# The first weight slabs of a decoder trunk in quarters, in turn with quarters of the input

**Profiler page.** One profiled execution on the slowest core, in us unless ns is written; L12 is line 12 of the kernel. 1 busy time (PEld: TensorE's weight loads), 2 busy tenths in 40 slices (PEclk: granted clock), 3 DMA queues, 4 the chain that ended last, 5 costly groups with the idle time before them and its releaser, 6 DMA issues.

```text
span 1232.1 us, 25350 instructions
## 1 busy us (share of the span) xinstructions
PE 1205.2 (98%) x9838; PEld 1189.6 (97%) x9838; DVE 925.5 (75%) x1424; ACT 606.7 (49%) x924; POOL 91.8 (7%) x106
## 2 busy tenths in 40 slices
PE   5999999999999999999999999999999999999998
PEld 5999999999999999999999999999999999998998
DVE  6897898888985644487879879988889764346763
ACT  6442655555556444545544435555555464455341
POOL 0000000000000011311120000000000000123000
PEclk9999999999999999999999999999999999999999
DMA  7665654455545654415555565555555445542362
GB/s 264 218 225 180 192 202 178 173 189 191 188 153 192 225 186 171 172 49 191 199 209 205 204 182 201 182 186 184 189 189 197 156 171 217 194 171 103 139 224 84
DMA packets 42018, 225.70 MB, mean 183 GB/s; under 512 B 6112, under 2 KB 12256, under 8 KB 17888
## 3 DMA queue, kind: packets, MB, share of 16 engines
q1 hardware_dynamic: 27936, 199.37, 45.0%
q10 hardware_dynamic: 14016, 25.42, 6.6%
HBM read 210.97 MB, written 13.81 MB: 182 GB/s over the span
## 4 chain that ended last, share of the span: by engine, by line
PE 85%; DVE 7%; DMA 3%; issue 2%; ACT 2%; ACTq 1%; DVEq 0%; SPq 0%
PE accum_all L442 26%; PE accum_all L443 25%; PE accum_all L444 25%; DMA raw<-w_in 2%; DVE wlo L996 2%; PE ps L508 2%; PE accum_all L537 1%; ACT whi L667 1%; PE accum_all L538 1%; PE accum_all L539 1%; DMA raw<-w_gate 1%; PE ps L458 1%; DVE tmp L1072 1%; ACTq L832 1%; PE ps L483 0%
## 5 line engine op out<-in xcount | busy, mean ns | idle before, releaser
L442 PE MATMUL accum_all<-a_hi,whi 128*128 128x264 f32 x2080 | 599.6, 288 | 13.7 <-DVE wlo L996 13.7
L443 PE MATMUL accum_all<-a_lo,whi 128*128 128x264 f32 x2080 | 590.4, 284 | 0.0
L444 PE MATMUL accum_all<-a_hi,wlo 128*128 128x264 f32 x2080 | 590.1, 284 | 0.0
L996 DVE TENSOR_TENSOR wlo<-raw,whi 128x2048 fp32r<-128x2048 f32 x186 | 431.4, 2321 | 192.9 <-ACT whi L667 191.1
L667 ACT ACTIVATE whi<-raw 128x2048 fp32r<-128x2048 f32 x182 | 347.5, 1911 | 168.1 <-DMA raw<-w_in 70.2
L442 PEld LDWEIGHTS accum_all<-a_hi,whi 128*128 128x128 f32 x2080 | 392.6, 189 | 20.4 <-issue 15.9
L443 PEld LDWEIGHTS accum_all<-a_lo,whi 128*128 128x128 f32 x2080 | 392.9, 189 | 0.1
L444 PEld LDWEIGHTS accum_all<-a_hi,wlo 128*128 128x128 f32 x2080 | 390.9, 188 | 0.0
L442 PE MATMUL accum_all<-b_hi,whi 128*128 128x264 f32 x672 | 190.8, 284 | 0.0
L443 PE MATMUL accum_all<-b_lo,whi 128*128 128x264 f32 x672 | 190.4, 283 | 0.0
L444 PE MATMUL accum_all<-b_hi,wlo 128*128 128x264 f32 x672 | 190.3, 283 | 0.0
(11 more groups left out here) (196 smaller groups left out, 1221.5 us busy)
## 6 DMA issues: line engine op xcount, KB each, us to landing
raw<-w_in SPq DMA_DIRECT2D x112, 1024.0 KB, 4.8
raw<-w_out SPq DMA_DIRECT2D x32, 1024.0 KB, 4.8
raw<-w_gate SPq DMA_DIRECT2D x32, 1024.0 KB, 4.8
s_new<-s_ret ACTq DMA_DIRECT2D x16, 512.0 KB, 3.6
ss_out<-s_new ACTq DMA_DIRECT2D x16, 512.0 KB, 2.9
raw<-w_pw SPq DMA_DIRECT2D x8, 1024.0 KB, 4.8
x<-x_t SPq DMA_DIRECT2D x4, 528.0 KB, 9.4
y_t<-x SPq DMA_DIRECT2D x4, 528.0 KB, 5.0
```

Of the source, the lines that this page charges most:

```text
L442: pe.matmul(accum[bank][:, 0:R], w_hi[:, w:w + P], hi, start=k == 0, stop=False)
L443: pe.matmul(accum[bank][:, 0:R], w_hi[:, w:w + P], lo, start=False, stop=False)
L444: mm = pe.matmul(accum[bank][:, 0:R], w_lo[:, w:w + P], hi, start=False, stop=k == k_tiles - 1)
L996: v.tensor_tensor(wlo[:, slot, :], raw[:, side, :], whi[:, slot, :].bitcast(F32), ALU.subtract).then_inc(s.lo_ready, 1)
```

**Starting point.**

| what | value |
|---|---|
| time, median of 3 runs | 1238.0 us (1233.59 to 1239.99) |
| the profiled execution's own time | 1233.84 us |
| its span | 1232.1 us |
| TensorE matmul busy | 1205.2 us (98%) |
| VectorE busy | 925.5 us (75%) |
| ScalarE busy | 606.7 us (49%) |
| bytes moved, mean rate | 225.70 MB, 183 GB/s |
| one transfer of a slab | 1024.0 KB |
| one quarter of x | 528.0 KB |
| `vecs`, `cst` | 336.0 KB, 424.0 KB |

**Task.**

```python
def _trunk(x, ...):
    for i in range(DEPTH):
        hn = _rms_norm(x, g_pre[i])
        m, S, buf = _mixer(hn, ...)
        ...

def _mixer(h, ...):
    z = h @ w_in                  # 2048 x 7168
    q, k, v, g_r, a, b, g_c = jnp.split(z, SPLITS, axis=-1)
    ...
```

**Patch.** The first two slabs are rounded and subtracted in quarters of 512 columns, the first one in turn with the quarters of x; the first quarter of slab 0 is a transfer of its own. ScalarE runs one tiny copy into a spare element of `small` at once. Only the 16 gain columns of layer 0 are loaded at first; the other vectors and the constants are issued behind the second slab, on SyncE's queue. TensorE waits for quarters in slabs 0 and 1. The third slab's rounding comes ahead of the squares and its subtraction ahead of their sum. The sum of x's squares on TensorE moves from tile 1 (k step 13) to tile 2 (k step 12), and the broadcast of the factor from tile 2 (k step 8) to tile 3 (k step 6), in layer 0.

The diff, without the declarations of the four new semaphores, of `spare` and of `quarter` (columns `SLAB // 4 * g` to `SLAB // 4 * (g + 1)`):

```diff
@@ -379,11 +386,20 @@
 
         for l in range(DEPTH):
             in_row = 56 * l
-            for j in range(4):
-
-                for g in {(0, 0): (0,), (0, 1): (1, 2, 3)}.get((l, j), ()):
+            if l == 0:
+                load_x(0)
+                row = P * 40
+                sp.dma_start(raw[:, 0, quarter(0)], w_in[row:row + P, quarter(0)]).then_inc(s.first_in, 16)
+                rest = slice(SLAB // 4, SLAB)
+                sp.dma_start(raw[:, 0, rest], w_in[row:row + P, rest]).then_inc(raw_in[0], 16)
+                for g in range(1, 4):
                     load_x(g)
-                load(l, S_C + j, j, w_in, P * (in_row + (40, 32)[j % 2] + j // 2), first=l == 0 and j < RAW)
+                load(0, S_C + 1, 1, w_in, P * 32, first=True)
+                sp.dma_start(vecs[:, 0, KT:VW], vecs_d[:, 0, KT:VW]).then_inc(s.vecs_in, 16)
+                sp.dma_start(vecs[:, 1, :], vecs_d[:, 1, :]).then_inc(s.vecs_in, 16)
+                sp.dma_start(cst[:, :], consts_d).then_inc(s.consts_in, 16)
+            for j in range(0 if l else 2, 4):
+                load(l, S_C + j, j, w_in, P * (in_row + (40, 32)[j % 2] + j // 2))
             with sp.Fori(1, 4) as i:
                 for j in range(4):
                     load(l, 4 * i + (S_C + j), j, w_in, P * (2 * i + (in_row + (40, 32)[j % 2] + j // 2)))
@@ -567,9 +583,19 @@
                 pe.wait_ge(s.consts_set, 1)
 
             for j in range(4):
-                gemm(l, 0, j, S_C + j, j, 0, KT, in_a,
-                     k_wait=(lambda k: pe.wait_ge(s.xin_ready, KT * l + k + 1)) if j == 0 else None,
-                     among={1: {4 if l else 13: sum_x}, 2: {2 if l else 8: lambda: stat_bcast(l, ST_X)}}.get(j, {}))
+                def as_it_comes(k):
+                    if j == 0:
+                        pe.wait_ge(s.xin_ready, KT * l + k + 1)
+                    if l == 0 and j < 2 and k % 4 == 0:
+                        if k < 12:
+                            pe.wait_ge(s.first_lo, 3 * j + k // 4 + 1)
+                        else:
+                            pe.wait_ge(s.lo_ready, j + 1)
+
+                among = {1: {4: sum_x}, 2: {2: lambda: stat_bcast(l, ST_X)}} if l else {
+                    2: {12: sum_x}, 3: {6: lambda: stat_bcast(l, ST_X)}}
+                gemm(l, 0, j, S_C + j, j, 0, KT, in_a, k_wait=as_it_comes, among=among.get(j, {}),
+                     fresh=l > 0 or j >= 2)
             with pe.Fori(1, 4) as i:
                 for j in range(4):
                     gemm(l, i, j, 4 * i + (S_C + j), j, 0, KT, in_a)
@@ -787,27 +813,46 @@
                                  scale=vec(l, V_GCN + c)).then_inc(s.silu_ready, 1)
 
         u_flat = u_buf[:, :, :].rearrange("p c r -> p (c r)")
-        act.dma_start(vecs[:, :, :], vecs_d).then_inc(s.vecs_in, 16)
-        act.dma_start(cst[:, :], consts_d).then_inc(s.consts_in, 16)
+        act.dma_start(vecs[:, 0, V_PRE:V_PRE + KT], vecs_d[:, 0, V_PRE:V_PRE + KT]).then_inc(s.gains_in, 16)
+
+        act.wait_ge(s.small_set, 1)
+        nc.scalar.activation(spare, spare, ACT.Copy)
 
         def first_hi(j):
             act.wait_ge(raw_in[j % RAW], 16 * (j // RAW + 1))
             nc.scalar.activation(whi[:, j, :], raw[:, j % RAW, :], ACT.Copy).then_inc(s.hi_ready, 1)
 
-        act.wait_ge(s.vecs_in, 16)
-        for g in range(4):
+        def part_hi(j, g):
+            if (j, g) == (0, 0):
+                act.wait_ge(s.first_in, 16)
+            else:
+                act.wait_ge(raw_in[j], 16)
+            nc.scalar.activation(whi[:, j, quarter(g)], raw[:, j, quarter(g)],
+                                 ACT.Copy).then_inc(s.first_hi if g < 3 else s.hi_ready, 1)
+
+        def first_x(g):
             act.wait_ge(s.x_in[g], 16)
             for k in range(4 * g, 4 * g + 4):
                 nc.scalar.activation(a_hi[:, k, :], x[:, k, :], ACT.Copy,
                                      scale=vec(0, V_PRE + k)).then_inc(s.xhi_ready, 1)
-            if g == 0:
-                first_hi(0)
-        first_hi(1)
+
+        act.wait_ge(s.gains_in, 16)
+        first_x(0)
+        part_hi(0, 0)
+        part_hi(0, 1)
+        part_hi(0, 2)
+        first_x(1)
+        part_hi(0, 3)
+        first_x(2)
+        first_x(3)
+        for g in range(4):
+            part_hi(1, g)
+        first_hi(2)
         for g in range(4):
             nc.scalar.activation(e_buf[:, 4 * g:4 * g + 4, :], x[:, 4 * g:4 * g + 4, :],
                                  ACT.Square).then_inc(s.sq0_ready, 1)
-        first_hi(2)
         first_hi(3)
+        act.wait_ge(s.vecs_in, 32)
 
         for l in range(DEPTH):
             last = l == DEPTH - 1
@@ -1225,20 +1270,38 @@
         v.memset(r_t[:, 3:4], 0.0).then_inc(acc_free[3], 1)
         v.memset(r_t[:, 4:5], 0.0).then_inc(s.msq_used, 2)
         dve.wait_ge(s.gc_ready, 1)
-        dve.wait_ge(s.vecs_in, 16)
-        for g in range(4):
+        dve.wait_ge(s.gains_in, 16)
+
+        def part_lo(j, g):
+            if g < 3:
+                dve.wait_ge(s.first_hi, 3 * j + g + 1)
+            else:
+                dve.wait_ge(s.hi_ready, j + 1)
+            v.tensor_tensor(wlo[:, j, quarter(g)], raw[:, j, quarter(g)], whi[:, j, quarter(g)].bitcast(F32),
+                            ALU.subtract).then_inc(s.first_lo if g < 3 else s.lo_ready, 1)
+
+        def first_x_lo(g):
             for k in range(4 * g, 4 * g + 4):
                 x_lo(0, k)
-            if g == 0:
-                lo(0, 0, 0)
-        lo(0, 0, 1)
+
+        first_x_lo(0)
+        part_lo(0, 0)
+        part_lo(0, 1)
+        part_lo(0, 2)
+        first_x_lo(1)
+        part_lo(0, 3)
+        first_x_lo(2)
+        first_x_lo(3)
+        for g in range(4):
+            part_lo(1, g)
+        lo(0, 0, 2)
         for g in range(1, 4):
 
             dve.wait_ge(s.sq0_ready, g + 1)
             dve.wait_ge(s.sq0_added, g)
             v.tensor_tensor(e_buf[:, 0:4, :], e_buf[:, 0:4, :], e_buf[:, 4 * g:4 * g + 4, :],
                             ALU.add).then_inc(s.sq0_added, 1)
-        lo(0, 0, 2)
+        dve.wait_ge(s.vecs_in, 32)
         dve.wait_ge(s.consts_in, 16)
 
         for l in range(DEPTH):
```

More of the change, by code:

```diff
@@ L124, in __init__ @@
     def __init__(self, nc):
+        self.gains_in = nc.alloc_semaphore("gains_in")
+        self.first_in = nc.alloc_semaphore("first_in")
+        self.first_hi = nc.alloc_semaphore("first_hi")
+        self.first_lo = nc.alloc_semaphore("first_lo")
         self.vecs_in = nc.alloc_semaphore("vecs_in")
@@ L316, in build @@
     minus_half = sm("minus_half", 140, 3)
-    held = sm("held", 156, 1)
+    held, spare = sm("held", 156, 1), sm("spare", 160, 1)
     accum_all = nc.alloc_psum_tensor("accum_all", [P, BANKS, 512], F32)
@@ L361, in rows @@
         return t[:, :, :].rearrange("p k r -> p (k r)")[:, bass.ds(tile * R, n * R)]
+    quarter = lambda g: slice(SLAB // 4 * g, SLAB // 4 * (g + 1))
     block = ctx.enter_context(nc.Block())
```

**Outcome.** Run time stayed within half a per cent, down by 0.27%.

The changed kernel takes 1232.97 us (median of 22 runs, 1231.32 to 1237.43) where the kernel before takes 1237.81 us (22 runs, 1233.23 to 1239.99). The ratio is 0.9973 with a 95% interval of 0.9963 to 0.9982: 2 to 5 us faster, about 3.3.

A forecast was written before the change was run, and what follows sets the result against it. TensorE was taken to bound the kernel; a start 6.3 us earlier, less slab 0's pace by x and two stalls of about 1 us, kept 3 to 3.5 us: 1234.5 us, 8 times in 10 between 1229 and 1238.5.

The forecast's parts named there:

- The start: TensorE's first wait, 13.7 us: first copy near 4.5 us, quarters let TensorE start near 7.4, 6.3 us earlier.
- The table load: ScalarE's table load before its first copies: the change takes its 1.28 us off the chain of TensorE's first wait.
- The vectors and constants: 760 KB that shared queues with x's first quarter go behind the second slab; third slab's transfer lands near 17.8 us.
- The two waits ahead of the third and the fourth slab: Stalls of about 1 us each: third slab's transfer behind 760 KB more, fourth slab's subtraction behind the later sum of squares.
- what survives the start: Of TensorE's 6.3 us earlier start, some 3 to 3.5 us were expected to survive.
- the pace of x in slab 0: Slab 0 cannot finish before all of x is rounded, near 14.5 us; slab 1 then ends near 21.
- that behind the start TensorE has work without gaps, and the rest moves along: After the first slabs and their stalls, TensorE works without gaps, so the surviving 3 to 3.5 us carry through.
- The danger named: Late constants and squares delay the statistic; stalls of 4 us or more on slabs 2 to 5, about 1240 us; slower 0.03.

The follow-up runs named there:

- a second comparison: The changed kernel again with no edit, in five rounds beside the kernel before: 1232.97 us (6 runs) beside 1238.04, ratio 0.9958 (0.9943 to 0.9973).

**Why the forecast came near, and where steps of it missed.**

The main cause is the early start by quarters: TensorE's first matmul comes at 7.95 us and not at 13.73, because slab 0 is rounded and subtracted by quarters. At the full clock 2.2 us of these 5.8 remain behind the start; the rest of the measured gain is that the changed kernel loses less where TensorE's clock falls to half. With the slabs whole again, and all else of the change kept, the first matmul came at 12.43 us and the kernel took 1.0008 (0.9997 to 1.0019) of the time before, so the quarters are needed. They are not enough by themselves: with the vectors and constants loaded at the start again, and the quarters kept, the ratio was 0.9992 (0.9978 to 1.0006). The forecast was 1234.5 us, 3.5 below the time before; measured were 1232.97 against 1237.81 us, with a ratio that says about 3.3 us. Its total came out partly by luck, as two of its terms were off in opposite directions: the lead was smaller than forecast, and a gain by the clock was not in it.

- **The start.** The forecast had the first matmul near 7.4 us, 6.3 earlier; measured 7.95, 5.8 earlier. The copies began at 4.81 us (4.5 was estimated), and a quarter of a slab cost 0.63 and 0.69 us, not a fourth of 1.91 and 2.29.
- **The table load.** The forecast took its 1.28 us off the chain to the first matmul. With the table loaded late again, the first matmul came 1.1 us later, but the second and the third slab only 0.1 us later, and the ratio to the kernel before was 0.9969 (0.9955 to 0.9984): off that chain, but not on the path to the end, which x's later quarters pace. TensorE's half rate ended 3.2 us after its first matmul there and 4.7 us after it in the changed kernel, which helped to catch up.
- **The vectors and constants.** The forecast let them stand in front of x or in front of the third slab. With them at the start again the first matmul stayed at 8.11 us, x's second quarter was copied 1.6 us later, the third and fourth slabs came 1.06 us later, and the ratio was 0.9992 (0.9978 to 1.0006). So their place counts, through x's second quarter rather than through the first. How much of the lost gain it explains is open, as the mean granted clock was also lower in those executions (0.995, where the kernel before has 0.9975).
- **The two waits ahead of the third and the fourth slab.** Forecast at about 1 us each; they took 1.0 and 1.2 us, for the causes named: with the vectors behind the third slab and the fourth subtraction ahead of the statistic, both were gone. That the first came out at 1.0 us is in part luck: the third slab's rounding began at 19.14 us, where its transfer was forecast to land near 17.8, and TensorE came to the end of the second slab 1.5 us later than forecast as well (22.5 for 21).
- **The term that was mis-sized: what survives the start.** The forecast kept 3 to 3.5 us: 6.3 less two waits of about 1 us each, and 0.8 to 1.3 for the pace of x in slab 0, which it did not work out. The traces show a lead of 2.2 us at the first transpose of the attention part (138.4 us after, 140.7 in the first profile of the kernel before) in both profiled executions of the changed kernel. Slab 0 gives back 1.1 us (the lead is 5.8 us at its first matmul and 4.7 at slab 1's), as it is paced by x and runs longer at half rate: 4.7 us after its first matmul, 3.65 before. The waits take 1.0 and 1.2, and 0.2 goes around the sum of squares and the broadcast. So the forecast missed by the start (0.5 us short) and by 0.2 each at the second wait and at the sum.
- **The step that failed: that behind the start TensorE has work without gaps, and the rest moves along.** The measured gain (ratio 0.9973, or 2.2 to 4.6 us by its interval; in a second comparison 0.9958, or 3.3 to 7.1) is larger than a lead of 2.2 us, and the clock makes the difference. In executions with a mean granted clock of 0.999 or 1.000 the changed kernel's median is 2.1 us below that of the kernel before (1231.84 against 1233.98 us, 6 and 15 executions); at 0.995 it is 4.4 us below (1233.22 against 1237.61, 5 and 8). The traces show one place of it. In three of five profiled executions of the kernel before, TensorE reached that transpose 2.3 to 3.2 us later than in the first, with its clock at half for a while behind the sum of squares (22 to 31 matmuls in 4.4 us, 38 in the first). The five reach it at 142.4 us on average, the changed kernel's two at 138.4: 4.0 us. Behind it the changed kernel's two lose 1.3 us more on average than the five do, with stretches at half clock near 156 and 525 us in both and near 1132 us in one, so their spans are 2.7 us shorter on average (1232.0 against 1234.7 us). In one execution of the changed kernel a stretch behind the sum of squares did not move the transpose (138.41 us with it, 138.44 without, and some 0.3 us of it at most were hidden by an earlier third slab): it fell where TensorE would wait for the fourth slab anyway, and the wait disappeared instead. With that wait removed, a stretch in the same place cost about 1.2 us again, and the kernel took 0.9971 (0.9956 to 0.9986) of the time before, no clear gain over the 0.9973 with the wait. So the new wait, a loss by the forecast, is a cushion for another loss.
- **The danger named**, that late constants and squares hold up the fifth slab and those behind it, did not come: no wait is shown there.

What stays open: that slab 0's pace by x hides a late rise of the clock as well was only argued, since no execution of the changed kernel with a rise as late as 6.1 us was seen (4.7 and 5.0 us were). Five and two traces are few for averages, and that the wait hides a slow stretch was seen in one execution. The changed kernel's clock falls no less often (mean granted clock 0.9965 over 22 executions, 0.9975 over 40 of the kernel before); how much of its smaller loss at the same clock is the hidden stretch, and how much the start, is not shown.

**What to carry to other kernels.**

Time to the first matmul is not the gain: follow the lead from slab to slab, until the supply that paces the new start (here x's quarters, the third slab's transfer and the order of VectorE's work) has been passed. Before two spans are compared, look at the granted clock in both traces, and compare at marks that lie behind the same work. Where executions of one kernel differ by more than the change, take several traces: a wait that looks like a loss in one may cost nothing in another, where it hides a slow stretch.

**What the runs showed of the hardware.**

- TensorE's granted clock fell to half though TensorE had no wait: behind 24 one-column matmuls that took 2.73 us in two of five executions of the kernel before, near the end of them (3.14 us) in a third, and in the changed kernel behind 16 one-column matmuls of 1.95 us that followed a wait of 0.19 us (20 matmuls in the next 3.40 us at a clock of 0.55). In other executions the same 24 matmuls left it at 1.00.
- At the start matmuls followed each other at half rate (0.22 us apart, 0.12 later) for 3.6 to 6.1 us after the first one in executions of one kernel, while the rows read 1.00 for the clock there. The Trainium skill ("TensorE: Matmul & The Clock Gate", section "Part 1: The HAM clock gate (the "warmup" mystery)") says that how many matmuls run slowly at the start differs from run to run of one kernel; the traces here agree.
- Work in quarters costs more than work in one piece: four quarters of a slab took 2.19 us on ScalarE (1.91 whole) and 2.49 on VectorE (2.29 whole).
